# Score products split by hand and stacked on TensorE's rows, attention blocks spread over more slots, VectorE alone on the last tiles

**Profile.** How to read it: one execution, slowest core, us unless ns; L and a number is a source line. 1 busy time by engine, 2 the same in 40 slices (tenths; PEclk the granted TensorE clock), 3 DMA queues, 4 the chain that set the end, 5 groups by cost and what they waited for, 6 DMA issues and landing times.

```text
span 2836.6 us, 50769 instructions
## 1 busy us (share of the span) xinstructions
PE 2772.7 (98%) x17622; PEld 2677.7 (94%) x17622; DVE 1245.7 (44%) x2788; ACT 926.9 (33%) x2337; POOL 1446.6 (51%) x2148
## 2 busy tenths in 40 slices
PE   7999999999999999999999999999999999999997
PEld 7999999999998999889899989998999899999996
DVE  5455354445337002663645175506541654500145
ACT  5425424433533113541422042204320432311343
POOL 3354344435437555566454645564556454455565
PEclk9999999999999999999999999999999999999998
DMA  5322122122124336872112111121121113433686
GB/s 184 102 79 72 54 78 78 50 69 78 60 90 150 99 97 188 266 235 63 50 46 68 51 38 53 59 60 36 55 61 59 38 46 107 127 98 97 194 256 217
DMA packets 370347, 277.17 MB, mean 98 GB/s; under 512 B 14441, under 2 KB 345514, under 8 KB 369066
## 3 DMA queue, kind: packets, MB, share of 16 engines
q1 hardware_dynamic: 316636, 188.52, 22.1%
q10 hardware_dynamic: 53542, 86.50, 8.8%
HBM read 217.19 MB, written 62.10 MB: 98 GB/s over the span
## 4 chain that ended last, share of the span: by engine, by line
PE 88%; DVE 5%; DMA 2%; POOL 2%; ACT 1%; issue 1%; ACTq 0%; POOLq 0%; SPq 0%; DVEq 0%
PE ps L581 55%; PE ps L682 19%; PE ps L620 3%; PE ps L752 3%; PE ps L778 2%; PE ps L765 2%; PE ps L668 2%; DMA raw<-in_b_w_out 1%; DVE xsp L1475 1%; DMA raw<-in_a_w_out 1%; PE ps L554 1%; POOL wsp L490 1%; ACT pt L1225 0%; DMA xp<-in_state_h 0%; DVE q L1709 0%
## 5 line engine op out<-in xcount | busy, mean ns | idle before, releaser
L581 PE MATMUL ps<-xsp,wsp 128*128 128x344 f32 (+2 forms) x10080 | 1640.8, 321 | 0.0
L581 PEld LDWEIGHTS ps<-xsp,wsp 128*128 128x128 f32 x10080 | 1584.4, 188 | 39.9 <-issue 37.8
L682 PE MATMUL ps<-xsp,wsp 128*128 128x320 f32 (+1 forms) x4032 | 647.9, 322 | 6.1 <-POOL wsp L490 6.1
L682 PEld LDWEIGHTS ps<-xsp,wsp 128*128 128x128 f32 x4032 | 640.8, 188 | 8.8 <-POOL wsp L490 5.8
L432 POOL CAST wsp<-raw 128x512 fp32r<-128x512 f32 x268 | 218.9, 817 | 629.4 <-PE ps L581 333.5
L437 POOL TENSOR_SCALAR raw<-raw,prm 128x128 f32<-128x128 f32 x640 | 233.6, 382 | 475.8 <-PE ps L581 461.7
L434 POOL TENSOR_TENSOR wsp<-raw,wsp 128x512 fp32r<-128x512 f32 x268 | 403.7, 1506 | 48.6 <-POOL wsp L432 48.6
L1574 DVE TENSOR_TENSOR acc<-acc,stg 128x640 f32<-128x640 f32 (+1 forms) x63 | 71.6, 1137 | 509.6 <-ACT stg L1107 257.8
L490 POOL TENSOR_TENSOR wsp<-raw,wsp 128x512 fp32r<-128x512 f32 x128 | 173.4, 1366 | 132.6 <-ACT wsp L1070 132.0
L952 ACT ACTIVATE raw<-raw,prm 128x128 f32<-128x128 f32 x496 | 153.4, 388 | 242.4 <-DMA raw<-in_a_w_in 141.1
L444 POOL TENSOR_TENSOR wsp<-raw,wsp 128x512 fp32r<-128x512 f32 x160 | 209.8, 1311 | 29.3 <-POOL wsp L441 29.3
(11 more groups left out here) (220 smaller groups left out, 2453.9 us busy)
## 6 DMA issues: line engine op xcount, KB each, us to landing
raw<-in_a_w_in SPq DMA_DIRECT2D x128, 256.0 KB, 2.8
raw<-in_a_w_out SPq DMA_DIRECT2D x128, 256.0 KB, 2.8
raw<-in_b_w_qg SPq DMA_DIRECT2D x128, 256.0 KB, 2.8
raw<-in_b_w_out SPq DMA_DIRECT2D x128, 256.0 KB, 2.7
o_t<-stg ACTq DMA_DIRECT2D x32, 320.0 KB, 2.3
xsp<-o_t ACTq DMA_DIRECT2D x16, 640.0 KB, 5.0
xsp<-x_t ACTq DMA_DIRECT2D x16, 640.0 KB, 7.0
x_t<-rc ACTq DMA_DIRECT2D x8, 1032.0 KB, 4.3
```

Of the source, the lines that this page charges most:

```text
L581: return pe.matmul(ps[:, b0 + g, 0:w], wsp[:, slots[j], wh, k, :], xsp[:, kk, xh, at:at + w], start=(j == 0 and k == 0 and n == 0), stop=( ...
L682: op = pe.matmul(ps[:, b0 + g, 0:w], wsp[:, j, wh, k, :], xsp[:, j * QK + k, xh, at:at + w], start=(j == 0 and k == 0 and n == 0), stop=(j ...
```

**Old kernel.**

- median of runs: 2837.38 us
- profiled execution: 2838.62 us, its span 2836.6 us
- TensorE busy: 2772.7 us (98%)
- VectorE, ScalarE, GpSimd busy: 1245.7 us (44%), 926.9 us (33%), 1446.6 us (51%)
- TensorE busy from 1700 to 2000 us (layer B): 297.77 of 300 us, granted clock 1.00
- VectorE, ScalarE, GpSimd busy in the same stretch: 139.78, 79.64, 159.70 us
- TensorE busy from 2760 to 2837 us (the end): 59.66 of 77 us, granted clock 0.87

**Reference program.**

```python
def sink_attend(q, k, v, dist, valid, sinks, table):
    s = jnp.einsum('...qhgd,...khd->...hgqk', q, k).astype(jnp.float32) * (1.0 / math.sqrt(HEAD_DIM))
    s = s + rel_bias(dist, table)
    s = jnp.where(valid, s, NEG_INF)
    ...
    m = jnp.maximum(jnp.max(s, axis=-1, keepdims=True), sk)
    p = jnp.exp(s - m)
    p = p / (jnp.sum(p, axis=-1, keepdims=True) + jnp.exp(sk - m))
    o = jnp.einsum('...hgqk,...khd->...qhgd', p, v.astype(jnp.float32))

def swa_layer(...):
    q, gate = jnp.split(rmsnorm(x, g_pre) @ w_qg, 2, axis=-1)
    ...
    y = o.reshape(B, T, ATT_WIDTH) * jax.nn.silu(gate)
    return x + rmsnorm(y @ w_out, g_post)
```

**Modification.**

- Scores: queries and keys are split into fp32r high and low parts by ScalarE and VectorE. A head's high and low queries are stacked on the 128 rows (`qa`, `qb`, a ring of four blocks), the keys' high parts are put twice on the rows (`keh`) and so are the low parts (`kel`). A block then takes four fp32r products of 128 rows instead of two f32 products of 64 rows; all four part products are summed. `k2` goes.
- Blocks: 32 blocks per iteration are spread over chunks 3 to 8 by a table, where four chunks had eight each. The exponential of the sink is computed by ScalarE from the sink and the maximum, in two instructions in place of one, and one VectorE operation goes.
- Memory: `keh` and `kel` lie on `raw`; layer B's weights land in the low half of `wsp` (`wland`) and are multiplied and split there, so a load waits for TensorE's use of the slot.
- Between layer B and the output product: the first two quarters of `y` are loaded ahead of the first output weights; those wait for the sample scores.
- The end: VectorE finishes all 16 of the last tiles.

```diff
+    z = ExitStack()
+    wland = sb("wland", [P, NQ, 2, QK, P], where=z)[:, :, 1]
+    z.close()
     wsp = sb("wsp", [P, NQ, 2, QK, P], F32R)
+    z = ExitStack()
+    keh = sb("keh", [P, SEQ], F32R, where=z)
+    kel = sb("kel", [P, SEQ], F32R, where=z)
+    z.close()
...
     k1 = sb("k1", [P, NT], where=z)
-    k2 = sb("k2", [P, NT], where=z)
     vn = sb("vn", [P, NBLK, 2, 2, HD], F32R, where=z)
     q = sb("q", [P, 2, NT], where=z)
+    qa = sb("qa", [P, 4 * BLK], F32R, where=z)
+    qb = sb("qb", [P, 4 * BLK], F32R, where=z)
...
-    kst = k2[:, 0:SEQ].rearrange("p (b n) -> p b n", n=P)
+    kst = raw[:, 0:2].rearrange("p a b c -> p (a b) c")
...
-    ATT_AT = [3, 4, 6, 8]
+    SLOT = [[25, 26, 28, 29, 30, 33, 34, 35], [36, 37, 38, 42, 43, 44, 45, 46],
+            [50, 51, 53, 54, 58, 59, 60, 62], [64, 65, 66, 67, 68, 69, 70, 71]]
+    ASK = [(24, 5), (35, 5), (49, 5), (64, 0.05)]
...
-                chunk(w, off, b + c * NQ)
+                for n in range(NQ):
+                    sp.wait_ge(S["w_used"], i * 40 + (c * NQ + n - NQ + Q_B + 1 + CREDIT))
+                    sp.dma_start(wland[:, n, :, :], w[:, n * QK:(n + 1) * QK, bass.ds(off, P)]).then_inc(RAW[n], 16)
...
-        first_chunks(w_ob, W_O2, slice(0, NQ))
         for n in range(4):
             sp.wait_ge(S[f"x1_out{n}"], 144)
         for kq in range(NQ):
+            if kq == 2:
+                sp.wait_ge(S["smp_pe"], 4 * (B_ITERS - 1) + 2)
+                first_chunks(w_ob, W_O2, slice(0, NQ))
             n = QK if kq < NQ - 1 else QK - 2
             lands(kq, Q_O2 - NQ, [(f"yb_out{m}", 32 * kq + 8 * n + 16) for m in range(2)], [(1, y_t, SEQ)], n)
...
-                    split(j, i * NBC + c + 1 + loads[j], i * 40 + c * NQ + j - NQ + Q_B, i * 40 + c * NQ + j + 1 + W_O1B,
-                          R_GKV if c < 2 else R_BPRE, j * QK, gained=i * 40 + c * NQ + j + 1)
-
-        with pool.Fori(0, B_ITERS) as i:
+                    n = i * 40 + (c * NQ + j + 1)
+                    hold(pool, RAW[j], (i * NBC + (c + 1 + loads[j])) * 16)
+                    hi, lo, w = wsp[:, j, 0], wsp[:, j, 1], wland[:, j]
+                    for k in range(QK):
+                        row = R_GKV if c < 2 else R_BPRE
+                        op = pool.tensor_scalar(w[:, k], w[:, k], prm[:, j * QK + k, row:row + 1], 1.0, ALU.mult, ALU.mult)
+                    op.then_inc(S["w_gained"], 1)
+                    hold(pool, S["w_gained"], n)
+                    for k in range(QK):
+                        op = pool.tensor_scalar(hi[:, k], w[:, k], 1.0, 1.0, ALU.mult, ALU.mult)
+                    op.then_inc(S["w_hi"], 1)
+                    hold(pool, S["w_hi"], n + W_O1B)
+                    pool.tensor_tensor(lo, w, hi.bitcast(F32), ALU.subtract).then_inc(S["w_split"], 1)
+
+        for j in range(NQ):
+            split(j, loads[j] + 1, j - NQ + Q_B, j + 1 + W_O1B, R_GKV, j * QK, gained=j + 1)
+        group(0, range(1, NBC))
+        with pool.Fori(1, B_ITERS) as i:
...
-        pool.wait_ge(S["rstd_ready"], 5)
-        for n, k in enumerate(POOL_FIN):
-            slot = fin[:, (k % 6) * RA:(k % 6) * RA + RB]
-            pool.wait_ge(LAND[k // QK], 224)
-            pool.wait_ge(S["fin_turned"], k + KT - 5)
-            pool.tensor_tensor(slot, land[:, k, 0, 0:RB], rstd[:, RA:NT], ALU.mult).then_inc(S["pool_step"], 1)
-            pool.wait_ge(S["pool_step"], 2 * n + 1)
-            pool.tensor_scalar(slot, slot, prm[:, k, R_BPOST:R_BPOST + 1], None, ALU.mult).then_inc(S["pool_step"], 1)
-            pool.wait_ge(S["pool_step"], 2 * n + 2)
...
-        def scores(i, j, b, bank):
-
-            n = i * 32 + j * NBLK + b
+        def scores(i, j, b):
+
+            n, c = i * 32 + j * NBLK + b, SLOT[j][b] // 8
+            bank = SETS[(c + 1) % 2]
+            pe.wait_ge(S["psum_read"], i * NBC + C_B + c + 2)
             pe.wait_ge(S["s_read"], n + 1)
-            if b == 0:
-                pe.wait_ge(S["psum_read"], i * NBC + Q_CHUNK[j] + C_B + 3)
-            e, lo = j // 2, max(b - 1, 0) * BLK
-            for hf in range(2):
-                keys, r = (k1 if hf == e else k2), slice(hf * HD, hf * HD + HD)
-                op = pe.matmul(ps[:, bank + hf, (BLK if b == 0 else 0):2 * BLK], q[r, j % 2, b * BLK:(b + 1) * BLK],
-                               keys[r, lo:(b + 1) * BLK], start=True, stop=True)
+            if b % 2 == 0:
+                pe.wait_ge(S["q_lo"], i * 16 + (j * 4 + b // 2 + 1))
+            if b == 0 and j in (0, 2):
+                pe.wait_ge(S["ke_lo"], i * 2 + (j // 2 + 1))
+            lo, ring = max(b - 1, 0) * BLK, slice(b % 4 * BLK, b % 4 * BLK + BLK)
+            for hf, queries in enumerate((qa, qb)):
+                for n, ke in enumerate((keh, kel)):
+                    op = pe.matmul(ps[:, bank + hf, (BLK if b == 0 else 0):2 * BLK], queries[:, ring], ke[:, lo:(b + 1) * BLK],
+                                   start=(n == 0), stop=(n == 1))
             op.then_inc(S["s_done"], 1)
...
-                if c - 1 in ATT_AT:
-                    scored = i * 32 + ATT_AT.index(c - 1) * NBLK + NBLK + 1
+                if 3 <= c - 1 <= 8:
+                    scored = i * 32 + sum(s < c * 8 for at_j in SLOT for s in at_j) + 1
...
-            act.wait_ge(S["psum_read"], i * NBC + C_B + 3)
-            act.activation(k2[0:HD, :], k1[HD:P, :], ACT.Copy)
-            act.activation(k2[HD:P, :], k1[0:HD, :], ACT.Copy)
...
+        def key_high(i, e):
+
+            if e == 0:
+                act.wait_ge(S["psum_read"], i * NBC + C_B + 3)
+                act.wait_ge(S["w_split"], W_B + NQ + CREDIT)
+            else:
+                hold(act, S["s_done"], i * 32 + 16)
+            for half in range(2):
+                op = act.activation(keh[half * HD:half * HD + HD, :], k1[e * HD:e * HD + HD, 0:SEQ], ACT.Copy)
+            op.then_inc(S["ke_hi"], 1)
+
+        def query_high(i, j, p):
+
+            cols, ring = slice(p * 256, p * 256 + 256), slice(p % 2 * 256, p % 2 * 256 + 256)
+            scored = i * 32 + j * NBLK + 2 * p - 2
+            if p == 0:
+                act.wait_ge(S["q_head"], i * 4 + (j + 1))
+            if p == 1:
+                act.wait_ge(S["psum_read"], i * NBC + Q_CHUNK[j] + C_B + 3)
+            if scored > 0:
+                act.wait_ge(S["s_done"], scored)
+            act.activation(qa[0:HD, ring], q[0:HD, j % 2, cols], ACT.Copy)
+            act.activation(qb[HD:P, ring], q[HD:P, j % 2, cols], ACT.Copy).then_inc(S["q_hi"], 1)
...
-            act.activation(mx[:, 3, :], mx[:, 2, :], ACT.Exp)
+            for hf in range(2):
+                col = i * 8 + j * 2 + hf
+                act.activation(mx[:, 3, hf:hf + 1], nsk[:, col:col + 1], ACT.Exp, bias=mx[:, 1, hf:hf + 1], scale=-1.0)
...
+            todo = [(9, 0, lambda: key_high(i, 0)), (16, 0, lambda: keys_values(i)), (47, 1.9, lambda: key_high(i, 1))]
+            for j in range(4):
+                for p in range(4):
+                    at, key = (SLOT[j][p * 2 - 2], 1.5) if p else (ASK[j][0], min(ASK[j][1], 1.5))
+                    todo.append((at, key, lambda j=j, p=p: query_high(i, j, p)))
...
-            own.link(dve.scalar_tensor_tensor(out=mx[:, 1, :], in0=mx[:, 0, :], scalar=-1.0, in1=sk, op0=ALU.mult, op1=ALU.min))
-            dve.tensor_tensor(mx[:, 2, :], mx[:, 1, :], sk, ALU.subtract).then_inc(S["negm"], 1)
+            dve.scalar_tensor_tensor(out=mx[:, 1, :], in0=mx[:, 0, :], scalar=-1.0, in1=sk, op0=ALU.mult, op1=ALU.min).then_inc(S["negm"], 1)
...
+        def key_low(i, e):
+
+            dve.wait_ge(S["ke_hi"], i * 2 + (e + 1))
+            rows_e = slice(e * HD, e * HD + HD)
+            for half in range(2):
+                op = dve.tensor_tensor(kel[half * HD:half * HD + HD, :], k1[rows_e, 0:SEQ], keh[rows_e, :].bitcast(F32), ALU.subtract)
+            op.then_inc(S["ke_lo"], 1)
+
+        def query_low(i, j, p):
+
+            cols, ring = slice(p * 256, p * 256 + 256), slice(p % 2 * 256, p % 2 * 256 + 256)
+            dve.wait_ge(S["q_hi"], i * 16 + (j * 4 + p + 1))
+            dve.tensor_tensor(qa[HD:P, ring], q[0:HD, j % 2, cols], qa[0:HD, ring].bitcast(F32), ALU.subtract)
+            dve.tensor_tensor(qb[0:HD, ring], q[HD:P, j % 2, cols], qb[HD:P, ring].bitcast(F32), ALU.subtract).then_inc(S["q_lo"], 1)
...
+            todo += [(10, 0, lambda: key_low(i, 0)), (48, 5, lambda: key_low(i, 1))]
+            todo += [(SLOT[j][p * 2 - 2], 4, lambda j=j, p=p: query_low(i, j, p)) for j in range(4) for p in (1, 2, 3)]
+            todo += [(*ASK[j], lambda j=j: query_low(i, j, 0)) for j in range(4)]
...
-                    todo.append((at + b + 4, 1, lambda j=j, b=b: output(i, j, b)))
-                    todo.append((at + b + 1, 2, lambda j=j, b=b: softmax_out(i, j, b, own)))
-                    todo.append((at + b + 2, 2.5, lambda j=j, b=b: probs_lo(i, j, b)))
-                    todo.append((at + b, 3, lambda j=j, b=b: softmax_in(i, j, b, own)))
+                    at = SLOT[j][b]
```

(81 more changed lines are left out.)

1 line of the change is left out of this document (removed).

**Effect.** New time over old: 0.9944, so faster.

The changed kernel takes 2821.43 us (median of 4 runs, 2815.97 to 2825.37), the kernel before beside it 2836.55 us (4 runs, 2834.84 to 2837.72): a ratio of 0.9944, with a 95% interval of 0.9932 to 0.9957. It is faster by 15 us, where 36 were forecast; the time lies at the upper edge of the range that was given.

The account below looks back on a forecast made before the run. TensorE was taken to bound the kernel in layer B (busy 297.77 of 300 us). Sum: 2837 - 33 (scores) - 4 (end) = 2800 us; predicted 2801 us, 8 times in 10 between 2786 and 2822, faster by over 0.2% at 0.92.

Parts of the forecast that it names:

- Scores cost 0.48 us instead of 0.63, and the 0.20 us of slower products behind them go: Layer B attention on TensorE: 0.15 us saved per block, up to 0.35 with the 0.20; 19 to 45 us over 128 blocks.
- An occasional new wait will eat some, I take 33 us: Layer B attention: narrower first blocks and occasional new waits reduce the 19 to 45 us saving, taken as 33 us.
- VectorE and ScalarE have room: Layer B: VectorE busy under half, ScalarE a quarter of the time, so both can take the splitting, some 39 us.
- The splitting of queries and keys as the way to slower: Query split lands in the softmax's chain; every block waits some 0.5 us, 64 us in all, ending near 2865 us.
- Weights that load only once their slot is used, counted as free: Layer B weight loads: three quarters of a chunk, over 17 us of products, remain between slot use and next use.
- The end: 4 us forecast: Last tiles: VectorE's 16 alone need about 16 us, against 21 us for 11 beside GpSimd; 4 us less.
- The change of order ahead of the output product, counted as nothing: Before the output product: its weights come later while its tokens come earlier, counted as 0 us.

**Why the forecast gain of 36 us came out as 15.**

**The main cause.** TensorE was relieved as forecast, by at least 9.2 us in each of four iterations of layer B, 37 us. More than half of that was given back because the softmax's round between VectorE and ScalarE, which had hidden behind TensorE, now ends last where attention blocks are dense. In the chunk that has a block in every slot, the last five turns of the round took 4.63 to 5.07 us in the iteration that was looked at, where TensorE needs about 4.23 us per block (2.83 for 18 products, 0.48 for the mix, 0.44 for the transposes, 0.48 for the scores). TensorE's waits rose from 1.85 to 6.75 us per iteration, 20 us over four, and an iteration fell from 290.57 to 286.3 us only, 17 us over four. With the 2.8 us gained at the end and some 3 us lost ahead of the output product that gives the measured gain to within 2 us. Leaving the sink's two exponentials out of the round, with TensorE's products untouched, made the kernel 22 us faster (2799.25 us, where 2801 had been forecast); packing the blocks densely again, with the stacked products kept, made it 50 us slower (2871.78 us).

**Scores cost 0.48 us instead of 0.63, and the 0.20 us of slower products behind them go: right, on both counts.** The chain after shows 0.46 us and 2.83 us, and with f32 scores put back 0.63 and 3.03 us return and the kernel takes 2835.34 us, level with before. The forecast gave 19 to 45 us for this, and the 37 us lie inside. Listed waits understate what waiting costs TensorE, so the relief is more likely near the upper end: by the kernel without the sink's exponentials, which waits least, it is 11 us per iteration, 44 in all.

**"An occasional new wait will eat some, I take 33 us": the step that failed.** The term for new waits was some few us, and it measured 20. The reason given was that VectorE and ScalarE have room, being busy under half and a quarter of the time. Their busy shares did stay far from full (164.46 and 109.18 of 300 us after the change, 55% and 36%), but the work of one block passes from VectorE to ScalarE and back, and VectorE, working in order, starts the next block's maximum only behind that. A round has to be timed from one start of its first operation to the next and set against TensorE's new time per block. It needed about 4.15 us before, after taking off 0.43 us in which it waited. Against a new 4.23 us that left 0.08 us of room, and the change made the round longer. The Trainium skill, page Perfetto Trace Analysis, section Identifying the Most-Contended Engine, finds the limiting engine by occupancy, and judges TensorE by its share of the peak rate and the busy share of its loads of weights. Here TensorE's loads did stay fuller than any other engine (286.61 of 300 us after), yet the chain in dense chunks ran through two engines that were busy for about half and a third, which occupancy alone does not show.

**What made the round longer.** Two additions are in the diff. The output addition went from the time of ScalarE's exponentials into the round (0.57 us); put back, it did leave the softmax's round, but the kernel took 2857.38 us, because TensorE's products of probabilities by values then wait until that addition has freed the PSUM bank that both use (56 us of waits). The sink's exponential in two instructions is neutral against the form before (2823.82 us with one), since VectorE's extra operation takes what ScalarE saves. A third part is not in the diff: VectorE's two small operations of the round, on 128x2, took 340 and 289 ns on average, 211 and 247 ns before. Every long one ended together with an operation of GpSimd, which splits the weights meanwhile; no run tried what this costs.

**The splitting of queries and keys as the way to slower: a real cost, far smaller.** The forecast had named as its worst case that every block would wait some 0.5 us for it, 64 us in all. Without the splitting of queries the kernel took 2812.68 us, so that it costs some 6 to 9 us, of which 3.2 us are waits of TensorE under its own name. VectorE's subtractions took 0.49 us each on average, where 0.30 had been reckoned.

**Weights that load only once their slot is used, counted as free: right.** No wait of TensorE in layer B names them.

**The end: 4 us forecast, 2.8 measured** (32.7 to 29.9 us from the last output product to the end). The forecast's own sum slipped: at its 0.94 us per tile, 16 tiles take 15 us and not 16, 6 us less than the 21 of before. But VectorE began a tile every 1.14 us, with operations of 0.56 and 0.63 us. The rate had been taken from one long operation (1.22 us for 1024 elements), and a part does not shrink with the length: one on 2 elements still took 0.16 us. Before the change the chain at the end also ran through GpSimd's five tiles, of about 3.9 us each, and not through VectorE's. That the tiles went faster without GpSimd agrees with the Trainium skill, page SBUF — State Buffer, section SBUF: two separate sides: a VectorE operation with two inputs in SBUF and a GpSimd operation that reads SBUF take the shared port by turns.

**The change of order ahead of the output product, counted as nothing: about 2.5 us lost.** With f32 scores put back, iterations are as long as before, and the stretch from the last value transposes to the last product of the output's first chunks took 290.4 us against 287.9. That loss and the gain at the end cancel, which is why that kernel is level with the kernel before. TensorE's wait there for VectorE's low parts of `y` rose from 5.3 to 8.4 us (7.2 us in the changed kernel). Which of the moved transfers causes it was not tried.

**What to carry to other kernels.**

When the fullest engine is relieved, find the next round of dependences in the profile and time one turn of it from start to start, less the waits in it, and add what the change itself puts into the round. The relief shows only down to that turn: here TensorE's time per block fell from 4.58 to 4.23 us, but the turn grew from 4.15 to between 4.6 and 5.1 us in the dense chunk. The busy shares of the engines in the round did not show this. Spreading the turns of such a round over stretches in which the fullest engine has other work hides part of it: here the spread was worth 50 us with the stacked products, without which the relief would have made the kernel slower.

**What the runs showed of the hardware beyond what was expected.**

- f32 products of 64 rows cost more than their own time: 0.63 us for a block's two, and 0.20 us more in the 18 fp32r products behind them (3.03 against 2.83 us). Four fp32r products of 128 rows and 256 columns took 0.46 to 0.48 us and left the products behind them at 2.83 us.
- A smaller tile did not save ScalarE time here: an exponential of 128x2 took 204 ns before, one of 128x1, with its own bias, 287 ns on average after, and two of them in place of one took 0.48 us.
- VectorE's operations on 128x392 took 856 and 1061 ns with GpSimd working on the same kind of tiles, 560 and 627 ns without. In layer B its operations on 128x2 took 0.16 us at the median, and all 84 of those in the round that took over 0.21 us after the change ended within 0.06 us of the end of a GpSimd operation.
